# Constant products in TensorE's waits between stages, and step sizes and expert tokens split differently

**Profiler page.** One profiled execution on the slowest core, in us unless ns is written; L12 is line 12 of the kernel. 1 busy time (PEld: TensorE's weight loads), 2 busy tenths in 40 slices (PEclk: granted clock), 3 DMA queues, 4 the chain that ended last, 5 costly groups with the idle time before them and its releaser, 6 DMA issues.

```text
span 2124.9 us, 27555 instructions
## 1 busy us (share of the span) xinstructions
PE 2029.0 (95%) x10098; PEld 1639.4 (77%) x10098; DVE 1571.6 (74%) x1519; ACT 1103.1 (52%) x1131; POOL 110.3 (5%) x77
## 2 busy tenths in 40 slices
PE   5999899999999999989888999999999999999997
PEld 4766678888888888857647888888888888888886
DVE  3675476666765686669637888888888879798898
ACT  3463422222222433422216777776877777687775
POOL 0001000000004100024200000000000000000100
PEclk9999999999999999999998999999999999999999
DMA  9362354344542123412046999999999999999994
GB/s 341 120 230 90 119 179 172 125 147 169 178 138 80 60 80 95 144 60 80 32 176 216 376 349 378 345 381 372 351 376 352 373 347 379 364 363 377 353 394 193
DMA packets 238187, 501.96 MB, mean 236 GB/s; under 512 B 10584, under 2 KB 51976, under 8 KB 238120
## 3 DMA queue, kind: packets, MB, share of 16 engines
q1 hardware_dynamic: 231976, 490.46, 64.3%
q0 software_dynamic: 1904, 5.89, 0.8%
q10 hardware_dynamic: 4240, 4.70, 0.6%
HBM read 494.71 MB, written 6.31 MB: 236 GB/s over the span
## 4 chain that ended last, share of the span: by engine, by line
PE 86%; DVE 8%; issue 2%; ACT 2%; DMA 1%; SPq 0%; ACTq 0%; DVEq 0%
PE PS L2448 13%; PE PS L2452 13%; PE PS L2451 13%; PE PS L2027 11%; PE PS L2029 11%; PE PS L2028 11%; PE PS L1967 3%; PE PS L2396 3%; DVE m_lo L1745 1%; PE PS L2491 1%; PE PS L2121 1%; DMA w_raw<-in_attn_w_qkv 1%; PE PS L2333 1%; PE PS L1980 1%; PE PS L2374 1%
## 5 line engine op out<-in xcount | busy, mean ns | idle before, releaser
L1745 DVE TENSOR_TENSOR m_lo<-m_raw,m_hi 128x2048 fp32r<-128x2048 f32 x336 | 751.3, 2287 | 139.9 <-ACT m_hi L1059 139.0
L1059 ACT ACTIVATE m_hi<-m_raw 128x2048 fp32r<-128x2048 f32 x336 | 621.6, 1908 | 67.1 <-DMA m_raw<-in_moe_w_gate 41.7
L2448 PE MATMUL PS<-m_hi,xe_hi 128*128 128x512 f32 x896 | 351.5, 392 | 9.8 <-DVE m_lo L1745 5.8
L2451 PE MATMUL PS<-m_lo,xe_hi 128*128 128x512 f32 x896 | 349.6, 390 | 0.0
L2452 PE MATMUL PS<-m_hi,xe_lo 128*128 128x512 f32 x896 | 349.6, 390 | 0.0
L2448 PEld LDWEIGHTS PS<-m_hi,xe_hi 128*128 128x128 f32 x896 | 168.7, 188 | 48.3 <-DVE m_lo L1745 9.0
L2452 PEld LDWEIGHTS PS<-m_hi,xe_lo 128*128 128x128 f32 x896 | 168.7, 188 | 35.4
L2451 PEld LDWEIGHTS PS<-m_lo,xe_hi 128*128 128x128 f32 x896 | 168.8, 188 | 34.5
L2448 PE MATMUL PS<-m_hi,hT_hi 128*128 128x512 f32 x448 | 179.3, 400 | 0.0
L2027 PE MATMUL PS<-a_hi,f_hi 128*128 128x512 f32 x448 | 175.3, 391 | 1.7 <-DVE a_lo L1408 1.7
L2452 PE MATMUL PS<-m_hi,hT_lo 128*128 128x512 f32 x448 | 174.9, 391 | 0.0
(11 more groups left out here) (344 smaller groups left out, 3171.5 us busy)
## 6 DMA issues: line engine op xcount, KB each, us to landing
m_raw<-in_moe_w_gate SPq DMA_DIRECT2D x112, 1024.0 KB, 5.3
m_raw<-in_moe_w_up SPq DMA_DIRECT2D x112, 1024.0 KB, 5.5
m_raw<-in_moe_w_down SPq DMA_DIRECT2D x112, 1024.0 KB, 5.2
slab<-in_w_mod SPq DMA_DIRECT2D x19, 2048.0 KB, 9.8
s_raw<-in_ssd_w_in SPq DMA_DIRECT2D x20, 1024.0 KB, 5.3
f_raw<-in_ffn_w_gate SPq DMA_DIRECT2D x14, 1024.0 KB, 5.1
f_raw<-in_ffn_w_up SPq DMA_DIRECT2D x14, 1024.0 KB, 5.1
f_raw<-in_ffn_w_down SPq DMA_DIRECT2D x14, 1024.0 KB, 4.9
```

Source lines behind the costliest of these rows:

```text
L1059: nc.scalar.activation(m_hi[:, v % HS_, :], m_raw[:, v % RS, :], ACT.Copy).then_inc(moe_hi, 1)
L1745: nc.vector.tensor_tensor(m_lo[:, v % RS, :], m_raw[:, v % RS, :], m_hi[:, v % HS_, :].bitcast(F32), ALU.subtract)\
L2448: ins = nc.tensor.matmul(bank, hi, w_hi, start=start, stop=False)
L2451: nc.tensor.matmul(bank, hi, w_lo, start=False, stop=False)
```

**Timings so far.**

| what | value |
|---|---|
| time, median of 3 runs | 2126.52 us (2124.62 to 2127.43) |
| profiled execution, its own time | 2126.86 us |
| its span | 2124.9 us |
| TensorE busy | 2029.0 us (95%) |
| VectorE busy | 1571.6 us (74%) |
| ScalarE busy | 1103.1 us (52%) |
| TensorE's share of the chain that ended last | 86% |
| mean granted clock | 0.98 |
| HBM | 236 GB/s over the span |

**Reference program.**

```python
for i in range(DEPTH):
    # h_lat, h_ctx: adaLN(RMSNorm) -> token mixer -> adaLN(RMSNorm) -> channel mixer
...
zxbcdt = a @ w_in
z, xbc, dt = jnp.split(zxbcdt, [SSD_D_INNER, SSD_D_INNER + SSD_CONV_CH], axis=-1)
xbc = jax.nn.silu(_dwconv_centred(xbc, conv_w, conv_b))
...
dt_f = jax.nn.softplus(dt[..., :SSD_N_HEADS] + dt_bias_f)      # step sizes, 32 heads, and dt_b
...
logits = (x @ router).astype(jnp.float32)
top_v, top_i = lax.top_k(logits, TOP_K)
gates = jnp.sum(jax.nn.one_hot(top_i, N_EXPERTS) * top_w[..., None], axis=-2)
for e in range(N_EXPERTS):
    out = out + gates[..., e:e + 1] * _swiglu(x, w_gate[e], w_up[e], w_down[e])
```

**Patch.** Three things. First, a helper on TensorE multiplies the identity with other constants, n times, into a bank that the next product will overwrite. It stands ahead of eight waits: four products ahead of the first norm, five narrow ones in the first modulation, six ahead of the q/k/v projection, nine, three and five ahead of the later norms, three ahead of the routing sums and two ahead of the first expert. Second, the step sizes are computed by channel as 24 one-pass products over all 512 tokens, between the first channel blocks, and transposed back; the softplus on VectorE is cut in three parts between channel blocks. Third, the experts' tokens are rounded in two halves of four blocks each, and TensorE waits for a half at a time.

```diff
+            def keep_busy(bank, n, c0=0):
+
+                for _ in range(n):
+                    nc.tensor.matmul(bank[:, c0:N], ident, const[:, c0:N], start=True, stop=True)
...
             pe.wait_ge(zeroed, 3)
+            keep_busy(open_v(v0["norm0"]), 4)
             for t in range(T):
...
+                    if (part, n) == (0, 1):
+                        keep_busy(bank, 5, 2 * P)
                     pe.wait_ge(mod0_in[u], 16)
...
             every = range(T)
+            keep_busy(open_a(a0["qkv"]), 6)
             project(0, 0, (0, 1))
...
                 tiles = NTILES[n]
+                keep_busy(open_v(v0[f"norm{n}"]), {1: 9, 2: 3, 3: 5}[n])
                 pe.wait_ge(xn_ready, sq_done[n] + len(tiles))
...
             norm_pe(2)
-            at_ready(2)
-
-            pe.wait_ge(params_in, 16 * 9)
-            g = v0["dt"]
-            bank = open_v(g)
-            for q in range(4):
-                for t in range(T):
-                    for k in (2 * q, 2 * q + 1):
-                        last = nc.tensor.matmul(bank[:, t * 2 * SH:(t + 1) * 2 * SH], aT[:, k, t * P:t * P + P], w_dt[:, k, :],
-                                                start=(k, t) == (0, 0), stop=k == KD - 1, skip_group_check=True)
-                last.then_inc(dt_used if q < 3 else v_full, 1)
+            def step_sizes(part):
+                g = v0["dt"] + part
+                bank = open_v(g)
+                if part == 0:
+                    pe.wait_ge(wdtlo_ready, 1)
+                    last = three(bank[0:2 * SH, :], [((w_dt_hi[:, k, :], w_dt_lo[:, k, :]), (a_hi[:, k, :], a_lo[:, k, :]))
+                                                     for k in range(KD)])
+                else:
+                    pe.wait_ge(dT_ready, 1)
+                    for t in range(T):
+                        last = nc.tensor.transpose(bank[:, 2 * SH * t:2 * SH * t + 2 * SH], dT[:, t * P:t * P + P],
+                                                   ident[0:2 * SH, 0:2 * SH])
+                last.then_inc(v_full, 1)
...
+                if 1 <= ct <= 2:
+                    step_sizes(ct - 1)
                 if 3 <= ct <= NXB + 2:
                     channels(ct - 3)
...
+            bank = open_v(v0["route"] + 1)
+            keep_busy(bank, 3)
             pe.wait_ge(mask_ready, 1)
-            bank = open_v(v0["route"] + 1)
...
+            keep_busy(ma_bank(("G", 0)), 2)
             pe.wait_ge(tables_ready, 1)
...
-                    if it == ("G", 0):
-
-                        pe.wait_ge(xlo_ready, 1 + j)
                     if kind in "GU":
                         for half in range(2):
                             v = 2 * m_u[it] + half
+                            if it == ("G", 0):
+
+                                pe.wait_ge(xlo_ready, 1 + half + 2 * j)
...
-            def rest_tokens(j):
-                dve.wait_ge(xhi_ready, j + 1)
-                nc.vector.tensor_tensor(xe_lo[:, :, :], xe, xe_hi[:, :, :].bitcast(F32), ALU.subtract).then_inc(xlo_ready, 1)
+            def rest_tokens(i, j):
+                dve.wait_ge(xhi_ready, 2 * j + i + 1)
+                nc.vector.tensor_tensor(xe_lo[:, 4 * i:4 * i + 4, :], xe[:, 4 * i:4 * i + 4, :],
+                                        xe_hi[:, 4 * i:4 * i + 4, :].bitcast(F32), ALU.subtract).then_inc(xlo_ready, 1)
```

More of the change, by code:

```diff
@@ L101, in backbone @@
         w_dt = sb("w_dt", [P, KD, 2 * SH])
+        w_dt_lo = nc.alloc_sbuf_tensor_at("w_dt_lo", [P, KD, 2 * SH], F32R, offset=nc.sbuf_base - 4 * KD * 2 * SH)
         mod_all = sb("mod_all", [P, 24 * P])
@@ L115, in backbone @@
         aT = AT_[:, :].rearrange("p (k n) -> p k n", k=KD)
+        w_dt_hi = nc.alloc_sbuf_tensor_at("w_dt_hi", [P, KD, 2 * SH], F32R, offset=modb_at + 4 * D)
+        dT = modb[0:2 * SH, 1, N:2 * N]
         slab = sb("slab", [P, 8 * 4096])
@@ L284, in backbone @@
         dve_step, act_step = sem("dve_step"), sem("act_step")
-        dt_used = sem("dt_used")
+        wdthi_ready, wdtlo_ready, dT_ready = (sem(n) for n in ("wdthi_ready", "wdtlo_ready", "dT_ready"))
         pads_ready, conv_ready, convs_ready, bT_ready = (sem(n) for n in (
@@ L380, in backbone @@
                               ("ffn", NFV * FC, 0), ("mod1", 3, 4), ("norm2", 4, 4),
-                              ("dt", 1, 0), ("xbc", NXB, NCT), ("dec", 0, 1), ("z", 0, LT * INNER // N),
+                              ("dt", 2, 0), ("xbc", NXB, NCT), ("dec", 0, 1), ("z", 0, LT * INNER // N),
                               ("cb", LT, 0), ("st", 0, 2 * SG), ("st2", 2 * SG, 0), ("yoff", 2 * LT * SG, 0),
@@ L952, in beside_root @@
                 modb_copies()
+                act.wait_ge(modu_added, FC)
+                act.wait_ge(params_in, 16 * 9)
+                nc.scalar.activation(w_dt_hi[:, :, :], w_dt[:, :, :], ACT.Copy).then_inc(wdthi_ready, 1)
                 act.wait_ge(v_full, v0["mod1"])
@@ L965, in _, with step_sizes @@
             round_scan(2)
-            act.wait_ge(params_in, 16 * 9)
             nc.scalar.activation(alog_b[:, :], alog_b[:, :], ACT.Exp).then_inc(alog_ready, 1)
-            act.wait_ge(sp_in, 1)
-            nc.scalar.activation(sp_u, sp_a, ACT.Exp).then_inc(sp_exp, 1)
+            def step_sizes():
+                act.wait_ge(sp_in, 1)
+                nc.scalar.activation(sp_u, sp_a, ACT.Exp).then_inc(sp_exp, 1)
             def silu_conv(ct):
@@ L990, in _ @@
                     silu_conv(ct - 1)
+                if ct == 2:
+                    act.wait_ge(v_full, v0["dt"] + 1)
+                    nc.scalar.activation(dT, v_bank(v0["dt"])[0:2 * SH, :], ACT.Copy).then_inc(v_free, 1)
+                    act.wait_ge(v_free, v0["dt"] + 1)
+                    act.sem_inc(dT_ready, 1)
+                if ct == 3:
+                    step_sizes()
                 act.wait_ge(a_full, g + 1)
@@ L1077, in fetch, with round_tokens @@
                 ins.then_inc(ma_free, 1)
-            def round_tokens(free):
+            def round_tokens(i, free):
                 act.wait_ge(ma_free, free)
-                nc.scalar.activation(xe_hi[:, :, :], xe, ACT.Copy).then_inc(xhi_ready, 1)
+                nc.scalar.activation(xe_hi[:, 4 * i:4 * i + 4, :], xe[:, 4 * i:4 * i + 4, :], ACT.Copy).then_inc(xhi_ready, 1)
             act.sem_inc(ma_free, 2)
@@ L1088, in _ @@
                 fetch(i, PS[:, 3 + i, :], i + 1)
-            round_tokens(4)
+                round_tokens(i, 3 + i)
             act.wait_ge(tables_ready, 1)
@@ L1104, in job @@
                         if cc == 0:
-                            act.wait_ge(xlo_ready, 1 + j)
+                            act.wait_ge(xlo_ready, 2 + 2 * j)
                         fetch(cc, ma_bank(it), m_a[it] + 3 + NMA * j)
-                        if cc == 1:
-                            round_tokens(m_a[it] + 1 + 2 + 2 + NMA * j)
+                        round_tokens(cc, m_a[it] + 1 + 2 + 2 + NMA * j)
                     elif kind == "G":
@@ L1558, in _ @@
                 dve.wait_ge(ahi_ready, 4 + q + 1)
-                dve.wait_ge(*((dt_used, q + 1) if q < 3 else (v_full, g + 1)))
                 nc.vector.tensor_tensor(a_lo[:, 2 * q:2 * q + 2, :], aT[:, 2 * q:2 * q + 2, :],
                                         a_hi[:, 2 * q:2 * q + 2, :].bitcast(F32), ALU.subtract).then_inc(alo_ready, 1)
-            nc.vector.tensor_tensor(dt_[:, :, :], v_bank(g)[:, 0:T * 2 * SH].rearrange("p (t h) -> p t h", t=T),
-                                    dtb_b[:, :].unsqueeze(1).to_broadcast([P, T, 2 * SH]), ALU.add).then_inc(v_free, 1)
+            dve.wait_ge(wdthi_ready, 1)
@@ L1565, in _ @@
+            nc.vector.tensor_tensor(w_dt_lo[:, :, :], w_dt[:, :, :], w_dt_hi[:, :, :].bitcast(F32), ALU.subtract).then_inc(wdtlo_ready, 1)
             rest_scan(1)
             rest_scan(2)
-            dve.wait_ge(v_free, g + 1)
             dtf = dt_[:, :, :].rearrange("p t h -> p (t h)")
-            nc.vector.scalar_tensor_tensor(out=sp_a, in0=dtf, scalar=-1.0, in1=dtf, op0=ALU.mult, op1=ALU.min).then_inc(sp_in, 1)
-            dve.wait_ge(sp_exp, 1)
-            step(nc.vector.tensor_scalar(sp_a, sp_u, 2.0, None, ALU.add))
@@ L1572, in _ @@
[L1572 to L1586, removed]
+            def step_sizes(part):
+                if part == 0:
+                    g = v0["dt"] + 1
+                    dve.wait_ge(v_full, g + 1)
+                    nc.vector.tensor_tensor(dt_[:, :, :], v_bank(g)[:, 0:T * 2 * SH].rearrange("p (t h) -> p t h", t=T),
+                                            dtb_b[:, :].unsqueeze(1).to_broadcast([P, T, 2 * SH]), ALU.add).then_inc(v_free, 1)
+                    dve.wait_ge(v_free, g + 1)
+                    nc.vector.scalar_tensor_tensor(out=sp_a, in0=dtf, scalar=-1.0, in1=dtf, op0=ALU.mult, op1=ALU.min).then_inc(sp_in, 1)
+                elif part == 1:
+                    dve.wait_ge(sp_exp, 1)
+                    step(nc.vector.tensor_scalar(sp_a, sp_u, 2.0, None, ALU.add))
+                    step(nc.vector.reciprocal(sp_a, sp_a))
```

(26 more changed lines are left out.)

**Forecast.** TensorE, busy 95% of the span, was taken to bound the kernel. Clock 5.5 us, routing about 1, step sizes 1 and halved tokens 0.6 were summed to 8 us of 2126.5: 2118.5 us, 8 times in 10 between 2112 and 2124.

**Effect.** The kernel needs nearly the same time, 0.17% less.

The kernel after takes 2122.4 us (median of 20 runs, 2121.09 to 2123.86) against 2126.19 us before (20 runs, 2124.29 to 2128.03): a ratio of 0.9983 with a 95% interval of 0.9977 to 0.9989, which is 3.8 us or 0.17% less. The forecast was 2118.5 us, so the direction was right, the time lies between 2112 and 2124 us, and half of the expected 8 us is missing; a gain of over 0.2% had a chance of 0.84 and did not come.

The account below looks back on a forecast made before the run.

Parts of the forecast that it names:

- The step that failed: step sizes: First channel block: 7.33 us of products replaced by 24 one-pass products, 5.5 us; less the uncovered token wait, 1 us gained.
- constants in a wait keep the clock up: Waits between stages: added products cost nothing inside them and hold 2.4 GHz; a full clock returns 7.8 us, 5.5 counted.
- Behind attention: Stretch after attention, granted clock 0.54: full clock would give back 2.3 us, less counted because VectorE's and ScalarE's rounding limits.
- The transposes at the norm after the FFN: Stretch after the dense FFN: a full clock would give back 1.7 us, less counted because rounding soon limits the products.
- the last norm and the router: Full clock would give back 1.6 us at the last norm; the routing stretch adds about 1 us.
- The nine, three and five products: Constants ahead of later norms, 0.86 us each: nine take 7.8 us of an 8.4 us wait, three 2.6 of 2.8.
- The first 60 us: Start of the kernel: the DMA engines are saturated there, so nothing was counted.
- the routing sums: Routing stretch, with three constant products expected to take 2.6 us: adds about 1 us of gain.
- At the first expert: Full clock would give back 2.2 us; two products (1.7 us) leave over 2 us idle, so the clock may fall again.
- The halved tokens: Experts' tokens in halves: the first expert starts about 0.6 us sooner, nothing changes at the other experts' starts.

**Why the prediction was half right.**

**The main cause.** The kernel gained 3.8 us and not 8 us because the stage of the step sizes gave back most of the lead that the constant products had won before it. In the traces the kernel after is 6.2 us ahead when the transposes of the norm after the FFN end, and 1.4 us ahead behind the SSD projection; in a second profile of it the lead falls from 7.1 to 2.5 us. TensorE stands still for 4.5 us ahead of the first channel block, where before it computed the step sizes for 7.3 us; it then runs 12 products at half clock, which costs 12 times 0.20 or 2.4 us; and 24 new products of 0.23 us (5.5 us), with four small transposes (0.4 us), stand where TensorE is busy anyway. That is 12.8 us in the place of 1.2 us of wait and 7.3 us of products, 4.3 us more by this sum, and the lead shrinks by 4.7 us. With the step sizes and the halved tokens alone, without any constant product, the kernel took 2129.8 us, 3.95 us more than before. With five more constant products in the 4.5 us it took 2118.9 us, about 3 us less than the whole change, and the 12 products ran at full clock: this part of the loss is the standstill's effect on the clock. The remaining parts, the wait itself and the new products where TensorE is busy, rest on the sum from the traces.

**The step that failed: step sizes.** The prediction set 7.33 us of plain products against 5.5 us of one-pass products and took 1 us as gained. The difference is 1.8 us, so 0.8 us was set against the wait for the rounded tokens, which the products had covered: it was named and priced far too low. It is 4.5 us: VectorE ends the modulation, then subtracts a weight half (2.28 us from 727.9 us on) and only then the first tokens. And the clock's fall behind it was not in the sum at all, although the prediction itself argued from falls behind such waits. The term was mis-sized by about 5.7 us, from 1 us gained to 4.7 us lost. That moving the token subtraction ahead of the weight half would shorten the wait is a reading of the trace and was not tried; by an estimate from the trace it is 0.9 us at most, since ScalarE's rounding of the first tokens ends only near 729.2 us and the subtraction starts at 730.1 us.

**Open: keeping the old step sizes does not help in the median.** With the change less its step-size part the kernel took 2122.6 and 2122.3 us in two series of 11 runs, beside 2121.8 us for the whole change on the chip of the second. Single executions reached 2116.3 us. Two traces show a part of the reason: the 32 narrow fp32 products (64 columns) took 7.3 us in an execution of 2117.9 us and 12.2 us in one of 2124.1 us, because the clock fell to half while TensorE was busy with them, and 8 products behind them ran at half clock (1.6 us). No execution near the median was traced, so how often this happens is not shown. The whole change has a smaller spread (2120.8 to 2123.9 us in 31 runs), and in both of its traces it loses 4.6 to 4.7 us in this stage. The Trainium skill, page "TensorE: Matmul & The Clock Gate", section "What's actually happening", says of the number of products at the low clock after a kernel's start that "it's run-variable" for the same kernel; the pair 7.3 and 12.2 us shows such a spread in the middle of this one.

**Right: constants in a wait keep the clock up.** Behind attention the prediction gave at most 2.3 us and counted less; the lead over the kernel before grew there from 0.95 to 2.57 us, with a granted clock of 1.00 in place of 0.54. The transposes at the norm after the FFN took 3.7 us in place of 5.4 us (1.7 us forecast). At the last norm and the router the lead grew from 1.5 to 4.0 us (1.6 and 1 us forecast). The nine, three and five products ahead of these three norms fitted into their waits, at close to the 0.86 us each that was expected (7.89 us for nine).

**Missed, small.** The first 60 us were counted as nothing and gave 0.95 us. A 2.1 us wait in the first chunk of the FFN vanished and gave 1.9 us; the trace puts it down to VectorE's work there, which waits for a load of modulation weights and started 4.8 us sooner (283.5 instead of 288.3 us). Both are gains, and they hide part of the miss above.

**Not gained: the routing sums and the first expert.** The three products ahead of the routing sums were expected to take 2.6 us and took 4.5, at half clock, and overran the wait; from the router's end to the read of the sums it is 5.1 us before, 5.4 us after, and 5.2 us with those three left out. At the first expert the forecast listed 2.2 us for the clock and doubted a part of it, since two products leave over 2 us idle; the idle time is 2.65 us, products run again at half clock from the third on, and the lead grows there by 0.7 us. The halved tokens were to start that expert 0.6 us sooner; from VectorE's last table value to its first product it is 1.55 us in place of 1.85, so 0.3 us. They change nothing at the others (0.9 us of wait before and after).

**What to carry to other kernels.**

Before moving a product off a place where it looks costly, ask what TensorE would do there without it. Work that stands in a wait costs nothing there; the same work where TensorE is busy anyway is paid in full, and the wait reappears, here with a fall of the clock. Products of 512 columns in a wait kept the clock up (7.9 us of them ahead of the norm after attention, granted clock 1.00 in place of 0.54); narrow products of 64 columns did so in one trace and not in another. If such work has to go, fill its place: five products of constants were worth about 3 us here. And one profile is not enough for a kernel whose clock sits on the edge: two executions of the same kernel differed by 4.9 us in one group of 32 products.

**What the runs showed of the hardware.**

- The clock falls under a busy engine too. In the traced execution of the variant with old step sizes, TensorE was busy 2.00 of 2.00 us in each stretch from 730 us on, with fp32 products of 64 columns, and the granted clock went to 0.74 and then 0.50, 1.2 GHz. A wait of 1.33 us had come just before; but in the other traced execution of this variant it was 1.34 us, and the clock stayed at 1.00. The same shows behind the router's 8-column products: the constants behind them, with no gap, took 4.52 us for six records in place of 2.6. It shows a third time near 874 us, behind fp32 products of 32 columns and with no gap at all (busy 2.00 of 2.00 us in each stretch from 864 us on): about 8 products of 512 columns then ran at half clock, 1.6 us, in the kernel before and in both profiles of the kernel after, and none in the two of the variant with old step sizes, in that with five more constants, or in that without the three routing constants, whose kernel is the same as the whole change up to that point. The Trainium skill, page "TensorE: Matmul & The Clock Gate", section "What's actually happening", names the low level idle and the high one busy; here the measurement decides, and an engine that the profile counts as fully busy ran at the low level.
- The fall can come during a wait or behind it. In the kernel after, the granted clock was 0.85 between 727 and 731 us, with no product in that stretch, and the first three products behind the 4.5 us wait were 0.56 and 0.43 us apart (0.31 and 0.23 us in the kernel with five more constants). With no constants used, the first three products of the first channel block still followed each other within 0.31 and 0.23 us behind 4.1 us of idle time, and only from the fourth on were they 0.43 us apart.
